# A limit on the weight tiles in flight during the first ten units of a streaming encoder layer

## The diff under test

Each of the first ten units now waits, ahead of its issue, for the landing of a tile three places before its first tile (for the whole units 5 to 9 that is the second tile of the unit two before). `landed` waits on SyncE for the same semaphore on which TensorE waits for that tile. The order of the transfers and everything from unit 10 on are as before.

```diff
--- before.py
+++ after.py
@@ -80,6 +80,8 @@
 
 PIECES = 6
 BY_BLOCKS = 5
+IN_FLIGHT = 3
+CLOSE = 10
 UNIT = {name: n for n, name in enumerate(STREAM)}
 
 
@@ -333,8 +335,16 @@
             pairs = {"a": w_a, "out": w_out, "up": w_up, "down": w_down}
             gated = {"gc": w_gc, "ga": w_ga, "gb": w_gb}
 
+            def landed(z):
+
+                n, at = unit_of(z)
+                sp.wait_ge(*((first_in[n], 16) if n < BY_BLOCKS and at == 0 else loaded(n)))
+
             def load(n):
                 stage, i = STREAM[n]
+                if BY_BLOCKS <= n < CLOSE:
+
+                    landed(2 * n - IN_FLIGHT)
                 if n >= RING:
 
                     sp.wait_ge(*freed(n - RING))
@@ -363,6 +373,8 @@
             def load_by_blocks(n):
                 stage, i = STREAM[n]
                 for half, done in enumerate((first_in[n], unit_in[n])):
+                    if 2 * n + half >= IN_FLIGHT:
+                        landed(2 * n + half - IN_FLIGHT)
                     sp.dma_start(ring[:, n, half * BLOCK:(half + 1) * BLOCK],
                                  first_blocks[stage][2 * i + half]).then_inc(done, 16)
```

## The program it belongs to

```python
def hybrid_layer(x, ...):
    h = rmsnorm(x, mix_norm_g)
    z = h @ w_in + b_in
    a_b, a_c, a_h, q, k, v, s_u, s_v, gate = jnp.split(z, SPLIT_POINTS, axis=-1)
    y_a = a_b * causal_dwconv(a_c * a_h, conv_a_w)
    y_b = sliding_window_attention(q, k, v, q_norm_g, k_norm_g, attn_sink)
    y_c = spatial_gating(jax.nn.gelu(s_u), jax.nn.gelu(s_v), sgu_norm_g, sgu_w, sgu_b)
    proj = jnp.einsum('bsnc,ncd->bsnd', jnp.stack([y_a, y_b, y_c], axis=2), w_branch)
    merged = jnp.sum(jax.nn.sigmoid(gate) * proj, axis=2)
    x = x + merged @ w_out
    hf = rmsnorm(x, ffn_norm_g)
    g, val = jnp.split(causal_dwconv(hf @ w_up, conv_f_w), 2, axis=-1)
    return x + (jax.nn.silu(g) * val) @ w_down
```

## Baseline

| | us |
|---|---|
| time before, median of 3 runs | 264.29 (263.89 to 266.71) |
| the profiled execution | 264.51 |
| its span on the slowest core | 262.6 (cores 260.6 to 262.6) |
| TensorE matmul busy | 256.8 (98%) |
| TensorE weight loads busy | 249.4 (95%) |
| VectorE / ScalarE / GpSimd busy | 159.5 / 81.4 / 6.6 |
| HBM read, mean rate | 74.11 MB, 284 GB/s |
| chain that ended last | TensorE 94%, DMA 4% (all of it the w_kq tiles) |

### Its profile

One profiled execution on the slowest core, in us unless ns is written; L12 is line 12 of the kernel. 1 busy time (PEld: TensorE's weight loads), 2 busy tenths in 40 slices (PEclk: granted clock), 3 DMA queues, 4 the chain that ended last, 5 costly groups with the idle time before them and its releaser, 6 DMA issues.

```text
span 262.6 us, 5249 instructions; the slowest of 8 cores (260.6 to 262.6 us)
## 1 busy us (share of the span) xinstructions
PE 256.8 (98%) x2112; PEld 249.4 (95%) x2112; DVE 159.5 (61%) x414; ACT 81.4 (31%) x143; POOL 6.6 (2%) x22
## 2 busy tenths in 40 slices
PE   8699999999999999999999999999999999999996
PEld 8699999999999999999999999999999999999994
DVE  0552277755945461412223278988888898888784
ACT  1455224542511712111111373234134223403400
POOL 0000000000300000000002200000000000000000
PEclk9999999999999999999999999999999999999999
DMA  6999999999999999788999998999999999991002
GB/s 162 289 326 334 356 323 342 261 299 336 350 330 331 280 292 291 254 255 250 331 340 329 351 329 288 328 321 316 352 318 341 331 357 315 342 333 56 2 0 80
DMA packets 18647, 74.97 MB, mean 285 GB/s; under 512 B 1472, under 2 KB 1984, under 8 KB 18624
## 3 DMA queue, kind: packets, MB, share of 16 engines
q1 hardware_dynamic: 18624, 74.64, 87.3%
HBM read 74.11 MB, written 0.52 MB: 284 GB/s over the span
## 4 chain that ended last, share of the span: by engine, by line
PE 94%; DMA 4%; SPq 0%; DVE 0%; issue 0%
PE psum L836 73%; PE psum L1012 12%; PE psum L900 5%; DMA ring<-in_w_kq 4%; PE psum L883 1%; PE psum L848 1%; PE psum L955 0%; PE psum L967 0%; PE psum L933 0%; PE psum L913 0%; PE psum L1001 0%; PE psum L918 0%; DVE scratch L820 0%; PE psum L938 0%; SPq L366 0%; SPq L369 0%
## 5 line engine op out<-in xcount | busy, mean ns | idle before, releaser
L836 PEld LDWEIGHTS psum<-scratch,ring 128*128 128x128 f32 x704 | 81.7, 190 | 1.6
L836 PE MATMUL psum<-scratch,ring 128*128 128x130 f32 x704 | 82.0, 274 | 0.0
L836 PE MATMUL psum<-h,ring 128*128 128x130 f32 (+1 forms) x640 | 76.3, 276 | 0.0
L836 PEld LDWEIGHTS psum<-h,ring 128*128 128x128 f32 x640 | 73.8, 191 | 0.2
L438 ACT ACTIVATE scratch<-psum,const_sb 128x130 f32<-128x130 f32 (+1 forms) x25 | 9.4, 374 | 51.8 <-PE psum L836 51.8
L564 DVE TENSOR_TENSOR split_lo<-ring,split_hi 128x2048 fp32r<-128x2048 f32 x11 | 25.1, 2284 | 0.0
L541 ACT ACTIVATE parts_hi<-scratch 128x128 fp32r<-128x128 f32 x22 | 6.8, 310 | 51.4 <-DVE scratch L809 51.4
L750 DVE TENSOR_TENSOR scratch<-psum,scratch 128x130 f32<-128x130 f32 x16 | 4.7, 293 | 29.5 <-PE psum L836 29.1
L432 ACT ACTIVATE split_hi<-ring 128x2048 fp32r<-128x2048 f32 x11 | 20.9, 1898 | 0.0
L1012 PE MATMUL psum<-split_hi,parts_hi 128*128 128x512 f32 (+1 forms) x46 | 19.3, 421 | 0.0
L1012 PE MATMUL psum<-split_lo,parts_hi 128*128 128x512 f32 (+1 forms) x46 | 17.8, 388 | 0.0
(11 more groups left out here) (142 smaller groups left out, 285.5 us busy)
## 6 DMA issues: line engine op xcount, KB each, us to landing
ring<-in_w_up SPq DMA_DIRECT2D x22, 1024.0 KB, 10.4
ring<-in_w_down SPq DMA_DIRECT2D x11, 1024.0 KB, 11.4
ring<-in_w_ga SPq DMA_DIRECT2D x8, 768.0 KB, 21.0
ring<-in_w_gc SPq DMA_DIRECT2D x8, 768.0 KB, 7.7
ring<-in_w_gb SPq DMA_DIRECT2D x8, 768.0 KB, 5.6
ring<-in_w_a SPq DMA_DIRECT2D x5, 1024.0 KB, 20.4
ring<-in_w_out SPq DMA_DIRECT2D x4, 1024.0 KB, 8.5
ring<-in_w_kq SPq DMA_DIRECT2D x5, 512.0 KB, 11.3
```

Source lines behind the costliest of these rows:

```text
L836: mm = pe.matmul(bank(z % 4, width), ring[:, n % RING, at + k * P:at + (k + 1) * P], moving[:, k, first:first + width], start=k == 0, stop ...
```

## On the chip

New time over old: 1.0158, so slower.

The kernel with the limit took 268.8 us (median of 4 runs, 268.52 to 269.12) against 265.5 us for the kernel before (4 runs, 263.89 to 267.63). The medians differ by 3.3 us, 1.2%; the recorded estimate of the ratio is 1.0158, with a 95% interval of 1.0122 to 1.0194. It is slower. The forecast was a win of 1.4 us.

A forecast was written before the change was run, and what follows sets the result against it. TensorE, busy 98% of the span, was taken as the bound. The 1.22 us wait plus 0.4 us from x_own summed to 1.6 us less, about 1.4 kept in measured time: 262.9 us, range 261.0 to 265.2.

The forecast's parts named there:

- TensorE's wait for the second w_kq tile would go: At the start, after the first product: the second w_kq tile lands in time, removing TensorE's 1.22 us wait.
- x_own would land some 0.4 us sooner: At the start: x_own lands sooner, moving VectorE's gains and the first product up; an estimated 0.4 us.
- The supply behind the first tiles would hold: Up to the w_a products: w_a half tiles land before TensorE wants them; 1.4 of the 1.6 us gain is kept.
- The slack of 1.3 us: Before the first w_a product: half tiles land near 24.3, TensorE wants the first at 25.66, about 1.3 us spare.
- Slower if the queues ran dry: Later units of the ten: rate falls from about 330 to 280 GB/s, some 3.7 us; slower by over 1%, chance 0.12.
- the absorption: In the w_a products: slack and earlier start absorb part of some 3.7 us lost, leaving the time near 266.

## Review

### Why the prediction was wrong

**Main cause.** The forecast was 262.9 us, a win; the kernel took 268.8 us beside 265.5. With three 512 KB tiles or two 1 MB units under way, a core did not draw weights as fast as TensorE uses them. From 20 to 45 us the rate of the median core fell from 339 to 296 GB/s, from 5 to 20 us from 297 to 276. That is 25 x 43 + 15 x 21 = 1.4 MB less by 45 us, about 4 us of transfers at 339 GB/s, and the end of the w_a products moved by 3.5 us on the median core. TensorE's waits for w_u, w_a and the sum over the previous tokens' x came to 2.5 us there, where the median core had none before. From there to the end the slowest core took 215.2 us in both kernels. With the limit at six tiles in place of three, and all its waits kept, the rate was 338 to 344 GB/s again and TensorE waited for nothing but the first tiles, at clocks of 0.84 to 0.96.

The rate can be estimated from the depth. Two units of 1.05 MB that land 7.9 us after their issue (the slowest core's median) give 2 x 1.05 / 7.9 = 265 GB/s, and that core's windows say 266. On the other cores, where the units took 7.2 to 8.4 us, the estimate is 8 to 15% under the measured 282 to 316: it leaves out the previous tokens' x, which the limit does not count, and the transfers behind the limit, which are free again from about 40 us. The 16 transfer engines were not idle for all that was lost: their busy share fell from 0.99 or 1.00 to 0.86 to 0.98 (median 0.94) and the rate by 13%, so roughly half of the loss is that they moved less while busy, for which no run shows a reason. TensorE went through three units in 10.8 us before (from the first w_a product at 25.66 to the sum at 36.46), which asks for 291 GB/s, and the 0.5 MB of the previous tokens' x has to come in the same stretch. The single tiles are no better off: three of 0.52 MB that land in 5.9 us give 267 GB/s, against 287 for four w_u products in 7.31 us.

The kernel before held its 339 GB/s over 25 us with the transfer engines busy all the time, so there was little to catch up with later: only from 40 to 45 us did four cores of the changed kernel move more, 373 to 399 GB/s, and by then TensorE had waited. The HBM Reference of the Trainium skill, section Specifications, puts the share of a core at about 358 GB/s when both cores of a pair stream; the 339 GB/s lie just under that. By the Trainium skill's page "DMA: Bandwidth & Descriptors", section on latency and other measured facts, the HBM access within a transfer's fixed cost grows with load; no run here takes that part by itself.

**Point by point.**

- *TensorE's wait for the second w_kq tile would go, 1.22 us.* This was read from the slowest core, and it was that core's own: across the cores the second q product started at 9.15 to 12.17 before and at 9.91 to 11.51 after, the median at 10.3 and 10.4. The worst core gained, the typical one did not.
- *x_own would land some 0.4 us sooner.* It did not move: VectorE waited for it 4.2 to 7.4 us before (median 5.5) and 4.2 to 6.8 us after (5.6). With fewer tiles behind it, the first transfer was no quicker.
- *The supply behind the first tiles would hold: the sum had a gain of 1.6 us, and 0.2 us off it for all else.* This is the step that failed. The prediction named the condition, that the landings of w_a move forward if TensorE starts sooner, and put nothing on its failing; the lost supply measured 3.5 us on the median core. A tile took less time from issue to landing (5.6 to 5.9 us in place of 14.4 to 16.8), but it was issued later by more: the first half tile of w_a at 18.2 in place of 7.3, the last unit of w_a at 39.6 in place of 18.9. On the slowest cores the first landed 0.3 us later and the last 5.4 us later. (The slack of 1.3 us that the prediction read is 1.6 by its own two numbers, 7.25 + 16.8 = 24.05 against 25.66. The first w_a product did start in time; the waits came behind it.)
- *Slower if the queues ran dry: from 330 to 280 GB/s over 7 MB, 3.7 us, partly absorbed, near 266, with a chance of 0.12.* The mechanism and the loss of transfer time were right (339 to 296 GB/s, about 4 us); the absorption and the chance were not. Of about 4 us, 3.5 came through: on the slowest core before, the w_a units had landed only 1 to 2 us ahead of their use. Times to landing of other 1 MB units stood on the page of the kernel before, 8.5 us for w_out and 10.4 for w_up. With two such units under way that is 247 and 202 GB/s, a rough estimate, since those times belong to the depth that they were taken at, but under the 291 that TensorE asks for. The prediction did not work it out.

The lines of the page before on which the last point rests (count, size, median us to landing; the third is for what follows):

```profile
ring<-in_w_up SPq DMA_DIRECT2D x22, 1024.0 KB, 10.4
...
ring<-in_w_a SPq DMA_DIRECT2D x5, 1024.0 KB, 20.4
ring<-in_w_out SPq DMA_DIRECT2D x4, 1024.0 KB, 8.5
```

**What was shown and what not.** That a depth of three lowers the rate and a depth of six does not is measured; that TensorE then waits is measured at the full clock for three. For six no run at the full clock was had, so that the time comes back with the rate is argued, not shown. The late x of the previous tokens is not the cause by itself: with the whole change TensorE waited 0.4 to 2.5 us for w_u or w_a ahead of the sum that needs it, on seven of eight cores, and with that x issued earlier it waited for w_a on five cores (295.1 us, beside 294.2 for the kernel before on that chip). With the single tiles' limit alone, two cores at the full clock waited 1.0 and 2.6 us for w_u, w_a and the sum, so that half is enough to cost time. With the other half alone, TensorE waited up to 1.5 us for the late sum at a clock of 0.97, and not at all for w_a at 0.85 to 0.94. No run of one half at the full clock from end to end was had, so the shares stay open. Where TensorE was granted 0.89 to 0.93 of its clock, the whole change cost 1.3 us in place of 3.3 us. That fits a supply measured against TensorE's pace; it may in part be clock given back after waits (a mean of 0.930 in place of 0.925 on the first four cores), and it is not proof.

### What to carry to other kernels

Before limiting what is in flight, multiply: bytes under way divided by their time from issue to landing is the rate that is left, and it has to exceed what the consumer uses per microsecond with room to spare. Here two units, 2.1 MB, in 7.9 us were 265 GB/s against a need of 291; with six tiles allowed, three units and the previous tokens' x, 3.65 MB, in 11.3 us were 323, and the measured rate was full. Count everything that is under way, and take a time to landing from a stretch of about the depth that is planned, since it grows with the depth: the same units took 20.4 us with no limit, by which two of them would seem to carry only 103 GB/s. A long time from issue to landing is no fault when the queue is full and the consumer does not wait, and a wait seen on the slowest core is first to be looked for on the others.

### What the runs showed of the hardware

One core's wait cost more than its length. On core 5 of the profiled change TensorE waited 2.26 us for w_a, and the next 64 matmuls took 9.07 us where another core needed 7.44. Windows of that core from 25 us (columns as above, the granted clock third from the end):

```profile
25.00:30.00 5.00, 2.74 (x23) 2.54 (x22) 1.58 (x5) 0.69 (x2) 0.00 (x0) 0.96 0.97 268
30.00:32.00 2.00, 2.00 (x11) 2.00 (x11) 0.00 (x0) 0.00 (x0) 0.00 (x0) 0.50 1.10 280
32.00:34.00 2.00, 2.00 (x15) 2.00 (x15) 0.35 (x1) 0.00 (x0) 0.00 (x0) 0.74 0.91 308
34.00:36.00 2.00, 2.00 (x21) 2.00 (x20) 0.51 (x2) 1.29 (x2) 0.00 (x0) 1.00 1.06 291
```

The clock fell to 0.50, the level of 1.2 GHz, behind the wait and was back at 1.00, 2.4 GHz, by 34 us: 1.6 us on top of the 2.26. Core 1 waited 2.24 us for w_a and core 6 2.60 us for the late sum, and both kept 1.00. The Trainium skill's page "TensorE: Matmul & The Clock Gate", Part 1, says that an idle TensorE is put at half rate and that activity releases it; core 5 agrees, and cores 1 and 6 show that a wait of that length or longer need not bring the fall.
